# Layer 1's two norms: diagonals ahead of weight remainders, context sums later on VectorE, and one run of rope transposes one group later

## The chip, the cores and the metric

One NeuronCore of a Trainium2 chip runs the whole program. The metric is the device time of one execution in microseconds (us). TensorE is called PE here, its loading of the stationary operand PEld, VectorE DVE, ScalarE ACT, GpSimd POOL, and SyncE, which issues the loads of the weights, SP.

## The reference, cut to what matters

A two-layer transformer block on 256 tokens ("x") and 256 context tokens ("ctx"), width 1024, is followed by two layers of a second kind. The change touches only the first block, between layer 0's feed-forward part and layer 1's.

```
def rms_norm(x, g):
    y = xf * lax.rsqrt(jnp.mean(xf * xf, axis=-1, keepdims=True) + NORM_EPS)
    return (y * g.astype(jnp.float32)).astype(x.dtype)
...
for l in range(DEPTH):
    update_ctx = l < DEPTH - 1
    h = rms_norm(x, g_mix[l]) * (1 + sc1) + sh1
    hc = rms_norm(ctx, g_mix[l]) * (1 + csc1) + csh1
    qa, ka, va, fb, qc, kc, vc = mixer_inputs(h, w_in[l], q_norm[l], k_norm[l], rope)
    qac, kac, vac, fbc, qcc, kcc, vcc = mixer_inputs(hc, w_in[l], q_norm[l], k_norm[l], None)
    ...
    x = x + gt1 * (o @ w_out[l])
    x = x + gt2 * swiglu(rms_norm(x, g_ffn[l]) * (1 + sc2) + sh2, w_gate[l], w_up[l], w_down[l])
    if update_ctx:
        ...
        ctx = ctx + cgt2 * swiglu(rms_norm(ctx, g_ffn[l]) * (1 + csc2) + csh2, w_gate[l], w_up[l], w_down[l])
```

## The kernel before

Activations lie in four tiles of 128 rows: X is tiles 0 and 1, C (context) tiles 2 and 3. Every float32 product is made as three matmuls: ACT copies a unit of weights (128x2048) into a rounded leading part `wh`, DVE subtracts it from `raw` and gives the remainder `wl` (`rest`, L1979), and PE adds hi*hi, hi*lo and lo*hi. `wh` and `wl` have two places each, `raw` has three. Each engine runs its own list of instructions in the order of the program; semaphores tie them together.

`split_ahead(ahead)` on DVE makes the remainders that are not yet made, up to `ahead` units beyond those used. It is called at chosen places, so a remainder's place in DVE's order is written by hand. ACT has a function of the same name for the leading parts (L1464).

A norm goes as follows. ACT squares and sums each half row (L1449), POOL adds the halves and takes the power -1/2 (`inv_sqrt`, L2806, L2812, L2814), and DVE scales an identity by it (`make_diag`, L2036). PE multiplies the rows by that diagonal, which transposes and normalizes them at once (`turn_rows`, L960). ACT writes the leading part `hTh` (L1749) and DVE the value and the remainder `hTl` (`rows`, L2098 and L2102), four pairs of chunks for X (s = 0) and four for C (s = 1). The next products read `hTh` and `hTl` chunk by chunk.

At the end of layer 0's feed-forward part (`ffn`), `gated_down` multiplies the last partial sums by the gate (L2622) on DVE. For an X tile DVE also adds the product to the residual (L2628); for a C tile POOL does that in `add_gated` (L2793), four adds, of which the first two wait for tile 2's products and the last two for tile 3's. In POOL's order all four stand ahead of every step of the C tiles' roots. Tile 3's products are not made in `ffn`: they are put aside in `in_norm` and made at a place inside `norm`.

Layer 1's projection (`proj_last`) has four blocks on PE: X with the "x" weights, C with "kv", X with "c", X with "v". A block has two units of weights and two tiles, so four groups of 12 matmuls, (0, 0), (0, 1), (1, 0), (1, 1), written (unit, tile). The dictionary beside a block says what PE does in front of a group. The turning of C's rows stands in front of group (1, 1) of the block "x". `turn_roped(n)` waits for DVE's n-th roped tile (L2325, L2327; L2333 for the two copied ones), then transposes it (L1029), and ACT copies it out (L1477), in its own order also ahead of the next weights' leading part.

`wout` in layer 1 has two halves; its DVE side delivers the groups with `deliver` (L2474, L2477). `deliver(t, hf, gated, between)` calls `between` after the multiplication and ahead of the add. The norm behind it ("norm1b", l = 1) turns tile 0 through all chunks first, then tile 1.

Of the kernel before, what the change touches and what calls it, by code (L numbers as in the profile page):

```python
# [31 lines left out]
SPLIT = 2  # L32
# [106 lines left out]
def build_program(nc, a, consts, out):  # L139
    ctx = ExitStack()  # L140
    with ctx:
# [289 lines left out]
        X, C = (0, 1), (2, 3)  # L431
# [250 lines left out]
        block = ctx.enter_context(nc.Block())  # L682
# [123 lines left out]
        def _(pe):  # L806
# [277 lines left out]
            def proj_last(l):  # L1084

                first, at = n_roped[0], c.now(evac_act)
                freed_at = dict(x=(at + 1, at + 2), kv=(at + 7, at + 8), c=(at + 9, at + 10), v=(at + 11, at + 12))
                pj[0] = 0

                def turn_roped(n, lo=0):  # L1090
                    pe.wait_ge(roped_ready, first + n + 1)
                    turn((512 - lo) // P, lambda x: roped[:, n % 2, lo + P * x:lo + P * x + P])

                def turn_context(n):
                    pe.wait_ge(evac_act, at + 3 + 2 * n)
                    turn(1, lambda x: kctx[:, n, :])

                def both(f, *args):
                    f(*args[0])
                    f(*args[1])  # L1100

                def block(tiles, name, in_front, fresh=None):
                    wide((unit[0], unit[0] + 1),
                         [(lambda n, t=t: (hTh[:, n, P * t:P * t + P], hTl[:, n, P * t:P * t + P]), 0, 512)
                          for t in tiles], 512, evac_act, in_front=in_front, fresh=fresh, free_at=freed_at[name])
                    unit[0] += 2

                block(X, "x", {(1, 1): lambda: turn_rows("norm1", l, 1, by_tile=False)}, ("norm1", l, 0))
                block(C, "kv", {}, ("norm1", l, 1))
                block(X, "c", {(0, 1): lambda: both(turn_context, (0,), (1,)), (1, 0): lambda: turn_roped(0),  # L1110
                               (1, 1): lambda: turn_roped(1)})
                block(X, "v", {(0, 1): lambda: both(turn_roped, (2, 384), (3, 384)), (1, 1): lambda: turn_roped(4)})
                turn_roped(5)
                n_roped[0] += 6
                c.next(evac_act, 12)
# [837 lines left out]
        def _(dve):  # L1953
# [15 lines left out]
            def split_ahead(ahead=SPLIT):  # L1969

                while n_split[0] < min(n_used[0] + ahead, barriers[passed[0]]):
                    rest(splits[n_split[0]][0], 0)
                    n_split[0] += 1
# [58 lines left out]
            def make_diag(s, tiles=(0, 1)):  # L2032

                for t in [2 * s + n for n in tiles]:
                    dve.wait_ge(rstd_ready, c.next(rstd_ready))
                    dve.tensor_scalar(diag[:, t, :], ident[:, :], rstd[:, t:t + 1], None, ALU.mult)\  # L2036
                        .then_inc(diag_ready, 1)
# [25 lines left out]
            in_norm = []  # L2063

            def norm(streams, which, l, step):


                def chunk_rows(s, ks):

                    at = slice(SEQ * s, SEQ * s + SEQ)  # L2070
                    for k in ks:
                        kk, x = k // 4 * 2 + k % 2, k % 4 // 2
                        value = value_slot(kk)[:, SEQ * x:SEQ * x + SEQ]
                        dve.wait_ge(hTh_ready, c.next(hTh_ready))
                        if kk in from_act(step, l, s):
                            dve.wait_ge(hval_ready, c.next(hval_ready))
                        else:
                            own(dve.tensor_scalar(value, ps[norm_banks(step, l, s)[kk]][:, SEQ * x:SEQ * x + SEQ],
                                                  scl[:, l, which, k, s:s + 1], mod[:, l, 3 * which, k, s:s + 1],
                                                  ALU.mult, ALU.add), value_made)  # L2080
                        own(dve.tensor_tensor(hTl[:, k, at], value, hTh[:, k, at].bitcast(F32), ALU.subtract), hT_ready)  # L2081

                def rows(s, pairs):

                    at = slice(SEQ * s, SEQ * s + SEQ)
                    for kk in pairs:
                        hi = hTh[:, 2 * kk:2 * kk + 2, at]
                        if kk in from_act(step, l, s):
                            slot = value_slot(kk)
                            c.next(hTh_ready, 2)  # L2090
                            dve.wait_ge(hval_ready, c.next(hval_ready, 2))
                        else:
                            slot = hval[:, 0, :]
                            dve.wait_ge(hTh_ready, c.next(hTh_ready, 2))
                            p_ = ps[norm_banks(step, l, s)[kk]]
                            for x in range(2):
                                k = 2 * kk + x
                                dve.tensor_scalar(slot[:, SEQ * x:SEQ * x + SEQ], p_[:, SEQ * x:SEQ * x + SEQ],  # L2098
                                                  scl[:, l, which, k, s:s + 1], mod[:, l, 3 * which, k, s:s + 1],
                                                  ALU.mult, ALU.add).then_inc(dve_chain, 1)  # L2100
                            dve.wait_ge(dve_chain, c.next(dve_chain, 2))
                        own(dve.tensor_tensor(hTl[:, 2 * kk:2 * kk + 2, at], slot.rearrange("p (k n) -> p k n", k=2),  # L2102
                                              hi.bitcast(F32), ALU.subtract), hT_ready)

                if (step, l) == ("norm1", 0):
                    chunk_rows(0, range(4))
                    ada_take(*ADA_HEAD[2], 1)
                    ada_keep(*ADA_HEAD[2])
                    make_diag(1)
                    chunk_rows(1, (0, 1))  # L2110
                    ada_take(*ADA_HEAD[3], 2)
                    chunk_rows(1, (2, 3))
                    split_ahead(2)
                    ada_keep(*ADA_HEAD[3], 5)
                    chunk_rows(0, range(4, 8))
                    chunk_rows(1, range(4, 8))
                    return
                for s in range(streams):
                    if (step, l) == ("norm1b", 1):
                        make_diag(s, (1,))  # L2120
                    split_ahead(1)
                    if step == "norm1" or s:
                        make_diag(s)
                    if step == "norm1" and s:
                        n_used[0] += 1
                        split_ahead()
                    if step == "norm1" and s == 0:
                        in_norm.pop()()
                    rows(s, (0, 1))
                    if step == "norm1" and s == 0:  # L2130
                        split_ahead(2)
                    if (step, l, s) == ("norm1b", 0, 0):
                        in_norm.pop()()
                    rows(s, (2, 3))
                    split_ahead(2)

            def low_pairs(pairs, banks, at, scale):
# [343 lines left out]
            def wout(tiles, gated):  # L2481
                if gated:
                    pj[0] = 0
                for hf in range(2):
                    n_used[0] += 1
                    if hf == 0:
                        split_ahead()
                    early_root = gated and len(tiles) == 2
                    if hf == 1:
                        split_ahead()  # L2490
                    for t in tiles:
                        if hf == 1 and t == 1 and early_root:
                            deliver(t, hf, gated, lambda: make_diag(0, (0,)))
                            continue
                        if hf == 1 and t == 2:
                            make_diag(0)
                        if hf == 1 and t == 3:
                            in_norm.append(lambda: deliver(3, 1, gated))
                            continue
                        deliver(t, hf, gated)  # L2500
                    n_used[0] += 1
                    if hf == 0:
                        split_ahead()

            def ffn(l):
# [149 lines left out]
                n_used[0] += 33  # L2655
                gated_down(range(2))
                if nt == 4:
                    split_ahead(1)
                    gated_down([2])
                    in_norm.append(lambda: gated_down([3]))  # L2660
                c.next(silu_ready, 22)
# [362 lines left out]
```

## Time and profile before

| | |
|---|---|
| median of 3 runs | 1533.42 us (1532.98 to 1533.55) |
| the profiled execution's own time | 1534.14 us |
| its span in the profile | 1532.4 us |
| mean granted clock of PE | 0.994 |
| PE busy | 1483.2 us (97%) |
| DVE busy | 1080.7 us (71%) |
| ACT busy | 682.5 us (45%) |
| POOL busy | 146.6 us (10%) |

The busy time of an engine is what its instructions took, without the waits between them. The granted clock is a share of full speed: 1.00 is 2.4 GHz and 0.50 is 1.2 GHz. A time like 623.61 is counted from the span's start. In a timeline the number behind an instruction in brackets is how long the engine stood idle before it, and what released it.

### The profile page before, as it was taken

The numbers are of one execution on the slowest core, as the hardware profiler recorded it, in microseconds if no ns is written. First come the engines' busy times: TensorE is split into PE (matmuls) and PEld (weight loads), VectorE is DVE, ScalarE is ACT, GpSimd is POOL, SyncE is SP. The second block draws the span as 40 slices with busy tenths as digits, with TensorE's granted clock in tenths as the row PEclk, the third lists the DMA queues.
The fourth block names the chain that finished last, engine by engine and source line by source line (L and its number), as shares of the span: only waits on it lengthen the run. The fifth ranks groups of instructions, "written<-read, shape, count | busy, mean of one in ns | idle before, by whom it ended". The sixth has DMA issues, their size and how long they took to land.

```text
span 1532.4 us, 23109 instructions
## 1 busy us (share of the span) xinstructions
PE 1483.2 (97%) x9099; PEld 1242.5 (81%) x9099; DVE 1080.7 (71%) x1613; ACT 682.5 (45%) x1075; POOL 146.6 (10%) x151
## 2 busy tenths in 40 slices
PE   6999999999999999999899999999999999999998
PEld 3775679878888888765799998789988988898896
DVE  2748645778888786888566668688866777976566
ACT  3446825221121211648443334645555656455563
POOL 1210102000000000320100000321000111200002
PEclk9999999999999999999999999999999999999999
DMA  8526423454445633344355554645533455463442
GB/s 335 201 90 217 108 81 112 158 176 148 142 162 204 236 134 110 119 156 111 110 165 193 182 183 149 194 158 175 162 111 112 165 163 180 146 192 115 131 137 87
DMA packets 171533, 237.94 MB, mean 155 GB/s; under 512 B 9084, under 2 KB 118692, under 8 KB 171304
## 3 DMA queue, kind: packets, MB, share of 16 engines
q1 hardware_dynamic: 171432, 236.55, 47.5%
q8 instruction: 69, 1.13, 0.3%
q14 instruction: 32, 0.26, 0.1%
HBM read 235.48 MB, written 1.05 MB: 154 GB/s over the span
## 4 chain that ended last, share of the span: by engine, by line
PE 84%; DVE 8%; ACT 3%; issue 2%; DMA 1%; POOL 1%; SPq 0%; POOLq 0%; DVEq 0%; ACTq 0%
PE psum L826 24%; PE psum L828 23%; PE psum L827 23%; PE psum L1129 3%; PE psum L1162 3%; PE psum L1149 3%; DVE wl L1979 2%; PE psum L841 1%; PE psum L960 1%; PE psum L1029 1%; DVE smax L2382 1%; ACT wh L1464 1%; PE psum L1203 1%; DMA raw<-in_w_ada 1%; DVE roped L2264 0%
## 5 line engine op out<-in xcount | busy, mean ns | idle before, releaser
L1979 DVE TENSOR_TENSOR wl<-raw,wh 128x2048 fp32r<-128x2048 f32 (+2 forms) x172 | 389.3, 2263 | 169.7 <-ACT wh L1464 103.2
L826 PE MATMUL psum<-hTh,wh 128*128 128x256 f32 (+1 forms) x1376 | 430.0, 313 | 4.7 <-DVE hTl L2102 3.2
L828 PE MATMUL psum<-hTh,wl 128*128 128x256 f32 (+1 forms) x1376 | 423.1, 308 | 0.0
L827 PE MATMUL psum<-hTl,wh 128*128 128x256 f32 (+1 forms) x1376 | 423.1, 307 | 0.0
L1867 ACT ACTIVATE wh<-raw 128x2048 fp32r<-128x2048 f32 x62 | 118.9, 1918 | 371.6 <-PE psum L828 371.6
L826 PEld LDWEIGHTS psum<-hTh,wh 128*128 128x128 f32 x1376 | 262.2, 191 | 23.1 <-issue 6.6
L827 PEld LDWEIGHTS psum<-hTl,wh 128*128 128x128 f32 x1376 | 262.4, 191 | 13.4 <-issue 0.7
L828 PEld LDWEIGHTS psum<-hTh,wl 128*128 128x128 f32 x1376 | 262.3, 191 | 12.7
L1464 ACT ACTIVATE wh<-raw 128x2048 fp32r<-128x2048 f32 (+2 forms) x110 | 206.3, 1876 | 109.0 <-PE psum L828 97.7
L826 PE MATMUL psum<-wh,hTh 128*128 128x512 f32 (+2 forms) x544 | 213.6, 393 | 8.6 <-DVE hTl L2081 4.1
L828 PE MATMUL psum<-wh,hTl 128*128 128x512 f32 (+2 forms) x544 | 209.5, 385 | 0.0
L827 PE MATMUL psum<-wl,hTh 128*128 128x512 f32 (+2 forms) x544 | 209.2, 385 | 0.0
L826 PEld LDWEIGHTS psum<-wh,hTh 128*128 128x128 f32 x544 | 103.1, 190 | 33.4 <-issue 8.4
L828 PEld LDWEIGHTS psum<-wh,hTl 128*128 128x128 f32 x544 | 103.1, 190 | 18.7
L827 PEld LDWEIGHTS psum<-wl,hTh 128*128 128x128 f32 x544 | 103.4, 190 | 17.1
L826 PE MATMUL psum<-wh,ffh 128*128 128x512 f32 x264 | 104.9, 397 | 0.1
L827 PE MATMUL psum<-wl,ffh 128*128 128x512 f32 x264 | 102.9, 390 | 0.0
L828 PE MATMUL psum<-wh,ffl 128*128 128x512 f32 x264 | 102.9, 390 | 0.0
L2382 DVE TENSOR_REDUCE smax<-psum 128x2 f32<-128x1024 f32 (+3 forms) x68 | 61.9, 910 | 44.0 <-PE psum L1134 21.5
L2538 DVE TENSOR_TENSOR scr<-psum,scr 128x512 f32<-128x512 f32 x108 | 70.5, 686 | 19.0 <-PE psum L828 18.7
L1639 ACT ACTIVATE work<-psum 128x512 f32<-128x512 f32 (+1 forms) x104 | 55.1, 565 | 41.0 <-PE psum L1149 40.9
L1624 ACT ACTIVATE work<-psum,shift 128x256 f32<-128x256 f32 (+4 forms) x118 | 64.4, 555 | 19.1 <-DVE shift L2384 16.6
(223 smaller groups left out, 1803.4 us busy)
## 6 DMA issues: line engine op xcount, KB each, us to landing
raw<-in_w_in SPq DMA_DIRECT2D x54, 1024.0 KB, 5.0
raw<-in_w_ada SPq DMA_DIRECT2D x24, 1024.0 KB, 5.2
raw<-in_w_gate SPq DMA_DIRECT2D x22, 1024.0 KB, 5.1
raw<-in_w_up SPq DMA_DIRECT2D x22, 1024.0 KB, 5.8
raw<-in_w_down SPq DMA_DIRECT2D x22, 1024.0 KB, 4.9
qkT<-in_w_ada SPq DMA_DIRECT2D x16, 1024.0 KB, 7.2
raw<-in_w_in SPq DMA_DIRECT2D x16, 768.0 KB, 4.3
vals<-in_w_ada SPq DMA_DIRECT2D x8, 1024.0 KB, 6.4
```

The costliest lines, as they stand in the source:

```text
L826: pe.matmul(o, left[0], right[0], start=first, stop=False)
L827: pe.matmul(o, left[0], right[1], start=False, stop=False)
L828: return pe.matmul(o, left[1], right[0], start=False, stop=last)
L1129: mm = pe.matmul(o[:, x, g * nk:g * nk + nk], u["q"][g][x], u["k"][g][x], start=g * nk % 512 == 0, stop=True, skip_group_check=True)
L1149: mm = pe.transpose(o[:, P * x:P * x + P], u["score"][:, f:f + P], ident[:, :])
L1464: act.activation(wh[:, w % SPLIT, 0:m], raw[:, u % RING, 0:m], ACT.Copy).then_inc(hi_ready, 1)
L1624: act.activation(u["score"][:, x * u["w"]:x * u["w"] + u["w"]], u["logits"][:, x, :], ACT.Exp, bias=shift[:, s, x:x + 1], scale=SCALE, acc ...
L1639: act.activation(flat[:, 512 * n:512 * n + m], ps[TURN[(u["turn0"] + n) % 2]][:, 0:m], ACT.Copy)\
L1867: act.activation(wh[:, w % SPLIT, :], raw[:, u % RING, :], ACT.Copy).then_inc(hi_ready, 1)
L1979: dve.tensor_tensor(wl[:, w % SPLIT, 0:m], raw[:, u % RING, 0:m], wh[:, w % SPLIT, 0:m].bitcast(F32), ALU.subtract).then_inc(lo_ready, 1)
L2382: link(dve.tensor_reduce(smax[:, s, :], u["logits"], AX.X, ALU.max))
L2538: dve.tensor_tensor(y, ps[down_bank(l, i, x)], y, ALU.add).then_inc(ysum_done, 1)
```

## The change

Four places of DVE's list and one of PE's differ, all of them of layer 1's two norms and of its projection.

1. End of layer 0's `ffn`: the remainder of the first "x" unit, which stood ahead of tile 2's gated products, is replaced there by the diagonal of tile 0.
2. `norm`, ("norm1", 1), s = 0: the diagonal of tile 1 comes first, then that remainder. Tile 3's gated products move from ahead of the first two pairs of X's rows to behind all four pairs. C's two diagonals stay behind them.
3. Layer 1's `wout`, second half: the remainder of the first gate unit is no longer made ahead of the two deliveries.
4. `norm`, ("norm1b", 1): that remainder now stands ahead of the diagonal of tile 1, behind the deliveries.
5. PE, `proj_last`: `turn_roped(1)` moves from the front of group (1, 1) of the block "c" to the front of group (0, 0) of the block "v", one group later.

No instruction is added or removed on any engine, and no load.

```diff
@@ proj_last, PE @@
                 block(X, "c", {(0, 1): lambda: both(turn_context, (0,), (1,)), (1, 0): lambda: turn_roped(0),
-                               (1, 1): lambda: turn_roped(1)})
-                block(X, "v", {(0, 1): lambda: both(turn_roped, (2, 384), (3, 384)), (1, 1): lambda: turn_roped(4)})
+                               })
+                block(X, "v", {(0, 0): lambda: turn_roped(1), (0, 1): lambda: both(turn_roped, (2, 384), (3, 384)), (1, 1): lambda: turn_roped(4)})
@@ norm, DVE @@
                 for s in range(streams):
+                    if step == "norm1" and s == 0:
+                        make_diag(s, (1,))
+                    split_ahead(1)
                     if (step, l) == ("norm1b", 1):
                         make_diag(s, (1,))
-                    split_ahead(1)
-                    if step == "norm1" or s:
+                    if s:
                         make_diag(s)
                     if step == "norm1" and s:
                         n_used[0] += 1
                         split_ahead()
-                    if step == "norm1" and s == 0:
-                        in_norm.pop()()
                     rows(s, (0, 1))
                     if step == "norm1" and s == 0:
                         split_ahead(2)
                     if (step, l, s) == ("norm1b", 0, 0):
                         in_norm.pop()()
                     rows(s, (2, 3))
+                    if step == "norm1" and s == 0:
+                        in_norm.pop()()
                     split_ahead(2)
@@ wout, DVE @@
                     if hf == 1:
-                        split_ahead()
+                        split_ahead(1 if early_root else SPLIT)
@@ ffn, DVE @@
                 gated_down(range(2))
                 if nt == 4:
-                    split_ahead(1)
+                    make_diag(0, (0,))
                     gated_down([2])
                     in_norm.append(lambda: gated_down([3]))
```

## Rows read from the trace of the kernel before

**Rows 1.** The page, part 1: PE's busy time, share of the span, instructions

```profile
PE 1483.2 (97%) x9099; PEld 1242.5 (81%) x9099; DVE 1080.7 (71%) x1613; ACT 682.5 (45%) x1075; POOL 146.6 (10%) x151
```

**Rows 2.** Timeline of PE, 595 to 662: start, us, what, [idle before]

```profile
623.61 0.71 PE L960 MATMUL psum<-qkT,resid 128*128 128x128 f32 x4 [0.70 <-DVE qkT L2036]
624.84 3.39 PE L960 MATMUL psum<-qkT,resid 128*128 128x128 f32 x28 [0.51 <-DVE qkT L2036]
628.66 0.47 PE L826 MATMUL psum<-wh,hTh 128*128 128x512 f32 x1 [0.43 <-DVE hTl L2102]
...
637.28 3.73 PE L960 MATMUL psum<-qkT,resid 128*128 128x128 f32 x32
```

**Rows 3.** Timeline of DVE, 590 to 656

```profile
619.23 2.29 DVE L1979 TENSOR_TENSOR wl<-raw,wh 128x2048 fp32r<-128x2048 f32 x1
...
622.63 2.15 DVE L2036 TENSOR_SCALAR qkT<-ident,rstd 128x128 f32<-128x128 f32 x2
624.70 1.27 DVE L2622 TENSOR_TENSOR scr<-psum,gates 128x512 f32<-128x512 f32 x2
626.70 0.99 DVE L2098 TENSOR_SCALAR work<-psum,scl,mod 128x256 f32<-128x256 f32 x2 [0.72 <-ACT hTh L1749]
...
633.54 1.42 DVE L2102 TENSOR_TENSOR hTl<-work,hTh 128x512 fp32r<-128x512 f32 x2
...
636.01 0.95 DVE L2036 TENSOR_SCALAR qkT<-ident,rstd 128x128 f32<-128x128 f32 x1 [0.73 <-POOL rstd L2814]
```

**Rows 4.** Timeline of POOL, 590 to 656

```profile
620.10 1.47 POOL L2812 TENSOR_TENSOR ss<-ss 128x1 f32<-128x1 f32 x1 [0.83 <-ACT scr L1449]
...
622.20 2.49 POOL L2793 TENSOR_TENSOR resid<-resid,scr 128x512 f32<-128x512 f32 x2
625.46 2.51 POOL L2793 TENSOR_TENSOR resid<-resid,scr 128x512 f32<-128x512 f32 x2 [0.77 <-DVE scr L2622]
632.80 0.22 POOL L2806 TENSOR_SCALAR ss<-ss 128x1 f32<-128x1 f32 x1 [4.84 <-ACT scr L1449]
...
635.93 0.96 POOL L2916 MEMSET gates<- 128x1024 f32 x1
```

**Rows 5.** Timeline of ACT, 590 to 656

```profile
625.65 1.93 ACT L1749 ACTIVATE hTh<-psum,mod,scl 128x256 fp32r<-128x256 f32 x4 [5.70 <-PE psum L960]
```

**Rows 6.** Timeline of PE, 644 to 690: the roped tiles' transposes

```profile
664.69 0.66 PE L1029 MATMUL psum<-ident,roped 128*128 128x128 f32 x4 [1.17 <-DVE roped L2327]
...
676.36 0.66 PE L1029 MATMUL psum<-ident,roped 128*128 128x128 f32 x4
```

**Rows 7.** Timeline of DVE, 644 to 690

```profile
669.83 0.23 DVE L2333 COPY roped<-rs 128x128 f32<-128x128 f32 x1
...
672.42 1.52 DVE L2316 TENSOR_TENSOR rsin<-rs,rope 128x256 f32<-128x256 f32 x1
...
676.01 0.29 DVE L2327 TENSOR_TENSOR roped<-rcos,rsin 128x128 f32<-128x128 f32 x1
676.34 0.43 DVE L2316 TENSOR_TENSOR rsin<-rs,rope 128x256 f32<-128x256 f32 x1
```

**Rows 8.** Timeline of DVE, 735 to 775: layer 1's wout and its norm

```profile
753.05 0.68 DVE L2474 TENSOR_TENSOR work<-psum,gates 128x512 f32<-128x512 f32 x1
...
758.98 0.28 DVE L2036 TENSOR_SCALAR qkT<-ident,rstd 128x128 f32<-128x128 f32 x1 [1.77 <-POOL rstd L2814]
```

**Rows 9.** Timeline of PE, 735 to 775

```profile
756.65 5.56 PE L960 MATMUL psum<-qkT,resid 128*128 128x128 f32 x32 [2.42 <-DVE qkT L2036]
```

**Rows 10.** Windows: length, PE busy (instructions), granted clock, DMA share, GB/s

```profile
757.70:761.10 3.40, 3.40 (x18) 0.50 0.01 5
761.10:764.50 3.40, 2.06 (x17) 1.00 0.00 0
...
973.00:976.20 3.20, 1.43 (x9) 0.99 0.00 1
976.20:983.00 6.80, 6.21 (x17) 0.50 0.55 158
```

## Prediction, made before the changed kernel ran

> **What bounds the kernel now.** I read the page first: PE is busy for 1483.2 of 1532.4 us [rows 1], so a reordering can only win back, or add, idle time of PE, and what its clock costs. Then the list of PE's waits, and for each place that the diff touches the timelines of PE, DVE, POOL and ACT side by side. The reader is to see four idle times. At layer 1's first norm PE waits 0.70 and 0.51 us for X's diagonals and 0.43 for the first remainder of the rows [rows 2]. Turning C's rows at 637.28 needs no wait [rows 2]; its second diagonal ended only at 636.96 [rows 3]. At the second roped tile PE waits 1.17 [rows 6], at the second norm 2.42 [rows 9]. That is all there is to win.
>
> Nothing is added or removed, so every term is a shift. Times are in the clock of the trace of before.
>
> **First norm, X's side.** PE would be free at 622.9 (623.61 less 0.70) [rows 2]. DVE is free at 619.23 [rows 3]; the first diagonal then takes its place there, and tile 2's two products follow it, done by 620.9 (two take 1.27 [rows 3]). POOL's sum at 620.10 took 1.47 us, because it ended only with the remainder that DVE ran from 619.23 to 621.52 [rows 3, 4]. With products out of PSUM in that place, the root of tile 1 is ready at about 621.0 and the second diagonal ends by 622.3, even if POOL's first add (1.25 us each [rows 4]) holds it up, as the two diagonals took 2.15 beside such adds [rows 3]. Both waits of PE go, and its turning starts at 622.9.
>
> What is late next is DVE. Before, ACT began 0.81 us after the second tile's turning began (625.65 against 624.84), and DVE's rows 1.05 later at 626.70 [rows 2, 3, 5]. Now ACT begins at 623.95 and the rows could begin at 625.0. But the remainder (2.29) starts only at 622.3, while POOL's second add runs to about 623.4. I found no row of a weights' remainder behind such an add. The nearest is the 128x256 operation at 672.42, 1.52 us where its like takes 0.43 [rows 7]: held 1.1 us. Bounds: not held, rows from 625.0; held, remainder from 623.4, rows from 625.7. I take 625.7, since both operands lie in SBUF in either case. PE's first product comes 1.96 after the rows' start (628.66 less 626.70) [rows 2, 3], at 627.6 instead of 628.66. So far 1.1 us won (bound 1.7).
>
> The Trainium skill, page "SBUF — State Buffer", section "Who interferes with whom", says that a DVE instruction with two SBUF inputs and a GpSimd instruction that reads SBUF exclude each other for the whole instruction, whoever is first. By that rule the remainder is held and the norm's sum is the 3.3 us below; if it did not hold here it would be 2.6.
>
> **First norm, C's side.** This is where I expect the loss. Tile 3's two products stood at 624.70 [rows 3]; POOL's last two adds ran from 625.46 to 627.97 and then POOL sat idle 4.84 us, until ACT came to C's squares [rows 4]. Now the products stand behind all four pairs of rows. The four pairs and the remainder between them took from 626.70 to 634.96, 8.26 us [rows 3]. From 625.7 they end at 634.0. The products run 634.0 to 635.2, the two adds 634.7 to 637.2 (they began 0.76 after the products began). Only then do C's root steps start on POOL, as all four adds stand ahead of them. From POOL's first root step at 632.80 to C's second diagonal at 636.01 it was 3.2 us, part of it waiting for ACT's squares; with all but the last square done I take 2.6. That is 639.8, and the diagonal takes 0.95 beside POOL's memset, as it did [rows 3, 4]: ready at 640.7.
>
> PE comes to this turning 8.62 us after its first product (637.28 less 628.66) [rows 2], so at 636.2. It waits for both diagonals, 4.5 us in all with a few transposes between, and starts the second tile at 640.75. Two of the 32 transposes are done by then (0.2 us), so PE is 640.75 - 0.2 - 637.28 = 3.3 us behind where it was. Bound by the other value above: 2.6. Queued behind DVE's diagonals are the remainder of the first "kv" unit and C's rows, and behind ACT's last square the leading part of that unit. They slip about as PE does: PE reaches "kv" at 644.0 + 2.7 = 646.7, the remainder is done near 643, C's first pair near 645. No further wait, and no recovery: later work on all engines is released by PE.
>
> **PE's clock.** Before, an idle 2.42 us was followed by 3.4 us at clock 0.50 (1.2 GHz), and 1.8 us idle within 3.2 by 6.8 us at 0.50 [rows 9, 10]. A new idle time of 4.5 us should do the same. At 0.50 PE loses half of the stretch, 1.7 or 3.4 us, less what falls into the waiting itself. I take 2.0, bounds 0 and 3.4.
>
> **Rope transposes one group later.** The wait of 1.17 [rows 6] goes, as PE runs the group in front of it. But DVE is busy nearly without a gap from there on, and PE meets it again: the third and fourth roped tiles are ready at 670.06 (669.83 + 0.23), the fifth at 676.30 [rows 7], and PE took the fifth at 676.36 without idling [rows 6]. Coming earlier, it waits there. ACT's copying-out of the moved tile now stands ahead of the last leading part of "v", but that remainder on DVE was behind the fourth roped tile anyway. Sum 0; bounds: +0.3, if POOL's cosines get in ahead of that remainder, and -1.17, if the whole wait were won.
>
> **Second norm.** Without the remainder in front of it, the first delivery starts when its group is done, 2.8 us ahead of PE's end at 754.23, near 751.5 instead of 753.05 [rows 8, 9]. The first diagonal waits for DVE's second multiplication and comes at 755.0, so PE starts at 755.4 and not at 756.65 [rows 9]. The second add ends at 756.05 instead of 757.2 (758.98 less 1.77) [rows 8]. Then, however, the moved remainder runs from 756.05 to 758.35, and POOL's sum for tile 1, due near 756.9, lies under it exactly as the one at 620.10 did [rows 4]. Its root and the diagonal end at 759.4, against 759.26 before [rows 8]. PE now has two waits, 1.2 and 2.2 us, and starts tile 1 where it did. Won: 0 to 0.6, the clock during tile 1 (0.50 before [rows 10]) deciding. Bounds: -1.1 (POOL not held: diagonal at 758.4, no slow clock) and +1.7 (more idle time, a slow stretch that reaches into the gate products). I take 0.
>
> **Sum.** 3.3 + 2.0 + 0 + 0 = +5.3 us. The profiled execution's own 1534.14 (span 1532.4 and 1.7 around it) becomes 1539.4; it lies 0.72 above the median of the runs, 1533.42, which becomes 1538.7.
>
> **The rivals.**
> - *C's diagonals late, but the clock stays full or falls inside the wait.* 2.6 to 3.3 us, less up to 1.1 from the second norm: +1.5 to +3.3, about 1535.9. For it: 1.34 us idle within 3.40, at the second norm's rows, was followed by no fall [rows 10]. Against: the wait is three times as long.
> - *The other side: the products are early enough.* The place is tile 3's products on DVE. If DVE came to them by 629.5, the second diagonal would be ready by 636.2 and PE would not wait; by 630.6 it breaks even. Then 1.1 is won here, 1.25 at the second norm and up to 1.17 at the rope: 1533.42 - 3.5 = 1529.9. Against: hard durations from 625.0 on give 633.3.
> - *The rule of the lock does not bind the remainder.* The rows begin at 625.0, the norm costs 2.6: +4.6, 1538.0, in the range of the forecast. The section named above speaks against it.
> - *A second slow stretch* in the second norm or both: +7.8, 1541.2.
>
> **How the numbers follow.** About 0.2% (3.07 us) is what a measurement of this kernel can tell from no change. Forecast with its slow clock, the lock or not: 0.69, slower by over 0.2%. First rival 0.19, of it 0.16 within 0.2% and 0.03 slower. The other side 0.08, of it 0.05 faster by over 0.2% and 0.03 within. Second slow stretch 0.04, slower. So 0.05 faster, 0.19 same, 0.76 slower. The range goes from 2.6 with no clock cost less 1.1 (1534.9) to 3.3 + 3.4 + 1.7 less 0.6 (1541.2).
>
> **What would show it.** Right: PE idle twice in front of C's turning, some 4 us, released by DVE's diagonals; POOL's last two adds near 635; a granted clock of 0.50 soon after; no wait at the second roped tile, but smaller ones at the third to fifth; POOL's sum under the remainder near 757. Wrong: C's turning without a wait, or a projection that ends earlier relative to the last "down" product than before.

## The result, and the profile after

The changed kernel is slower: 1536.81 us median of 11 runs (1535.66 to 1537.94) against 1531.67 (11 runs) of the kernel before beside it, a ratio of 1.0032 (95% interval 1.0024 to 1.0040). That is +4.9 us, 3.7 to 6.1 by the interval. The forecast was +5.3 us and 1538.7. It was made on runs of before with a median of 1533.42; those beside the changed kernel lie 1.75 lower, and the difference of the medians is 5.1.

The two profiled executions are only 1.8 us apart (spans 1532.4 and 1534.2; own times 1534.14 and 1535.96). The one of before had more stretches at clock 0.50 than the one of after had behind the changed part: 3.4 us from 757.7 and 6.8 from 976.2, against 3.4 from 961.8. So the two are compared stage by stage, not by their spans. The stretch from 757.7 lies inside the second norm, which matters for one of the stages below.

First the timeline of PE at the first norm, which answers to [rows 2].

```profile
623.11 3.73 PE L960 MATMUL psum<-qkT,resid 128*128 128x128 f32 x32
...
627.72 0.47 PE L826 MATMUL psum<-wh,hTh 128*128 128x512 f32 x1 [0.88 <-DVE hTl L2102]
...
638.95 0.71 PE L960 MATMUL psum<-qkT,resid 128*128 128x128 f32 x4 [2.46 <-DVE qkT L2036]
...
640.94 5.00 PE L960 MATMUL psum<-qkT,resid 128*128 128x128 f32 x28 [1.27 <-DVE qkT L2036]
```

X's transposes run in one piece, without the 0.70 and 0.51 of before. The first product comes 0.94 earlier by the span, and 1.30 earlier against the feed-forward part, which lies 0.36 later in this execution. Then PE stands idle 2.46 and 1.27 us in front of C's turning, where it did not wait before, and the last 28 transposes take 5.00 us where X's 28 took 3.39. Now DVE, which answers to [rows 3]. In the changed file the lines from `norm` on are two higher or so: L2624 is L2622 of before, on POOL L2795 is L2793, L2814 is L2812 and L2816 is L2814.

```profile
619.59 0.29 DVE L2036 TENSOR_SCALAR qkT<-ident,rstd 128x128 f32<-128x128 f32 x1
...
621.34 1.30 DVE L2036 TENSOR_SCALAR qkT<-ident,rstd 128x128 f32<-128x128 f32 x1
622.56 3.38 DVE L1979 TENSOR_TENSOR wl<-raw,wh 128x2048 fp32r<-128x2048 f32 x1
625.86 0.98 DVE L2098 TENSOR_SCALAR work<-psum,scl,mod 128x256 f32<-128x256 f32 x2
...
634.05 1.29 DVE L2624 TENSOR_TENSOR scr<-psum,gates 128x512 f32<-128x512 f32 x2
638.61 0.29 DVE L2036 TENSOR_SCALAR qkT<-ident,rstd 128x128 f32<-128x128 f32 x1 [3.27 <-POOL rstd L2816]
639.94 0.94 DVE L2036 TENSOR_SCALAR qkT<-ident,rstd 128x128 f32<-128x128 f32 x1 [1.04 <-POOL rstd L2816]
```

The remainder behind the second diagonal took 3.38 us instead of 2.29. Tile 3's products run at 634.05, and the two diagonals of C end at 638.9 and 640.9. Counted from tile 0's first product, as the feed-forward part lies 0.36 later here, they come 0.36 earlier in the time of before. POOL, which answers to [rows 4], shows what lies between them.

```profile
620.46 0.20 POOL L2814 TENSOR_TENSOR ss<-ss 128x1 f32<-128x1 f32 x1 [0.82 <-ACT scr L1449]
...
621.27 2.52 POOL L2795 TENSOR_TENSOR resid<-resid,scr 128x512 f32<-128x512 f32 x2
634.82 2.52 POOL L2795 TENSOR_TENSOR resid<-resid,scr 128x512 f32<-128x512 f32 x2 [11.03 <-DVE scr L2624]
637.43 0.22 POOL L2808 TENSOR_SCALAR ss<-ss 128x1 f32<-128x1 f32 x1
...
639.34 0.57 POOL L2816 TENSOR_TENSOR rstd<-ss,mhalf 128x1 f32<-128x1 f32 x1
```

POOL waited 11.03 us for DVE's products and began C's first root step at 637.43, 4.6 later than before (4.3 counted from tile 0's product). The windows of PE show the clock (columns: length, busy with instructions, granted clock, DMA share, GB/s).

```profile
637.00:641.00 4.00, 0.77 (x5) 0.99 0.00 0
641.00:644.40 3.40, 3.40 (x16) 0.51 0.20 39
644.40:648.00 3.60, 3.60 (x24) 1.00 0.98 364
```

At the second norm, [rows 9]:

```profile
760.61 2.05 PE L960 MATMUL psum<-qkT,resid 128*128 128x128 f32 x16 [1.18 <-DVE qkT L2036]
764.56 2.05 PE L960 MATMUL psum<-qkT,resid 128*128 128x128 f32 x16 [1.90 <-DVE qkT L2036]
...
768.29 0.35 PE L826 MATMUL psum<-hTh,wh 128*128 128x256 f32 x1 [1.68 <-DVE hTl L2102]
```

One wait of 2.42 became two, 1.18 and 1.90, with the clock full this time. POOL's sum for tile 1 lay under the moved remainder:

```profile
759.08 0.19 POOL L2814 TENSOR_TENSOR ss<-ss 128x1 f32<-128x1 f32 x1 [1.48 <-ACT scr L1449]
...
761.99 1.55 POOL L2814 TENSOR_TENSOR ss<-ss 128x1 f32<-128x1 f32 x1 [2.06 <-ACT scr L1449]
```

### The profile page after: what moved, and what is told of

It is laid out like the page before. It is cut to its first block, busy times and chain, and to the rows that moved or that the text cites. A ratio compares the mean times of both kernels' runs of the same rounds, so it can differ in the third digit from the quotient of the medians.

```text
span 1534.2 us, 23109 instructions
## 1 busy us (share of the span) xinstructions
PE 1483.1 (97%) x9099; PEld 1242.9 (81%) x9099; DVE 1080.7 (70%) x1613; ACT 683.6 (45%) x1075; POOL 145.1 (9%) x151
## 3 DMA queue, kind: packets, MB, share of 16 engines
HBM read 235.48 MB, written 1.05 MB: 154 GB/s over the span
## 4 chain that ended last, share of the span: by engine, by line
PE 84%; DVE 8%; ACT 2%; issue 2%; POOL 2%; DMA 1%; SPq 0%; POOLq 0%; DVEq 0%; ACTq 0%
PE psum L826 24%; PE psum L828 23%; PE psum L827 23%; PE psum L1129 3%; PE psum L1162 3%; PE psum L1149 3%; DVE wl L1979 2%; PE psum L841 1%; PE psum L960 1%; PE psum L1029 1%; DMA raw<-in_w_ada 1%; DVE smax L2384 1%; PE psum L1203 1%; POOL work L2950 0%; PE psum L1134 0%
```

## The experiments

The profiles are compared by three lengths, each between two starts read from the timelines of one execution: A, from the first gated product of tile 0 on DVE (613.42 in before) to the context's transposes on PE (657.20), which is the first norm and the projection's first half; B, from there to the last roped tile's transposes (679.62); C, from PE's last values of layer 1's first attention that it idled 0.43 for (731.14) to the second norm's first product (763.56). All in us; the time is the median, the ratio is to the runs of the kernel before on the same chip, with its 95% interval. Each length is read from a single execution, so where a row's C holds a stretch of slow clock and another's does not, they differ by that too. That is so for before (32.42) and all_but_late_sums (32.06).

| kernel | A | B | C | time | ratio |
|---|---|---|---|---|---|
| before | 43.78 | 22.42 | 32.42 | | |
| changed | 48.35 | 22.25 | 31.93 | 1536.81 | 1.0032 (1.0024 to 1.0040) |
| late_sums_alone | 49.29 | 22.38 | 31.90 | 1538.70 | 1.0042 (1.0028 to 1.0056) |
| all_but_late_sums | 45.80 | 22.28 | 32.06 | 1534.18 | 1.0010 (1.0001 to 1.0019) |
| rope_alone | 43.73 | 22.30 | 31.91 | 1532.15 | 0.9998 (0.9989 to 1.0008) |
| second_norm_alone | 43.73 | 22.38 | 31.94 | 1531.39 | 1.0001 (0.9992 to 1.0010) |
| filled_wait | 46.76 | 22.28 | 31.94 | 1535.11 | 1.0018 (1.0009 to 1.0028) |
| filled_first_wait | 48.50 | 22.25 | 31.93 | 1537.18 | 1.0031 (1.0021 to 1.0042) |
| filled_before_bank | 44.59 | 22.25 | 31.93 | 1532.16 | 1.0003 (0.9994 to 1.0012) |
| second_norm_diag_first | 44.55 | 22.29 | 30.85 | 1532.53 | 1.0002 (0.9993 to 1.0012) |
| remainder_between | 42.98 | 22.25 | 30.86 | 1531.59 | 0.9991 (0.9982 to 0.9999) |
| products_after_two_pairs | 44.22 | 22.25 | 30.89 | 1531.08 | 0.9997 (0.9988 to 1.0006) |
| remainder_between_filled | 43.00 | 22.32 | | 1528.95 | 0.9985 (0.9976 to 0.9994) |

The last has no C: its waits at the second norm are filled.

### The parts one at a time

**late_sums_alone**, on the kernel before:

```diff
-                    if step == "norm1" and s == 0:
-                        in_norm.pop()()
                     rows(s, (0, 1))
...
                     rows(s, (2, 3))
+                    if step == "norm1" and s == 0:
+                        in_norm.pop()()
```

> The kernel before with one edit: the context's last gated products (tile 3) behind all four pairs of X's rows. Nothing else of the change. My theory (late context sums make POOL's adds, C's roots and C's two diagonals late): the rows still begin near 626.7, the products run at about 635.0, POOL's last two adds at 635.7 to 638.2, the second diagonal of C ends near 641.7, PE waits some 4.4 us in front of C's turning, and a slow stretch of its clock costs up to 1.7 more: +4.4 to +6.1 us, clearly slower. Rival (the loss comes from the moved remainders or the rope transposes): no wait in front of C's turning and a time within 0.1% of before.

Timeline of PE of that kernel:

```profile
624.79 0.71 PE L960 MATMUL psum<-qkT,resid 128*128 128x128 f32 x4 [0.72 <-DVE qkT L2036]
626.01 3.39 PE L960 MATMUL psum<-qkT,resid 128*128 128x128 f32 x28 [0.51 <-DVE qkT L2036]
...
640.98 0.71 PE L960 MATMUL psum<-qkT,resid 128*128 128x128 f32 x4 [2.47 <-DVE qkT L2036]
642.97 4.73 PE L960 MATMUL psum<-qkT,resid 128*128 128x128 f32 x28 [1.27 <-DVE qkT L2036]
```

This one move makes two waits of 3.74 us, lengthens A by 5.51, and is the whole loss and more: +6.4 us by its ratio (4.3 to 8.6), at or a little over the upper end of the 4.4 to 6.1 expected. Before it stand the two short waits for X's diagonals that the rest of the change removes.

**all_but_late_sums** is the changed kernel with that move undone.

```diff
                     rows(s, (2, 3))
-                    if step == "norm1" and s == 0:
-                        in_norm.pop()()
...
+                    if step == "norm1" and s == 0:
+                        in_norm.pop()()
                     rows(s, (0, 1))
```

> The changed kernel with the context's last gated products back ahead of X's rows. My theory: no wait in front of C's turning, clock full there; the first product at the place it had before (the 1.3 us won by the early diagonals are used up by the products, 1.3 us on DVE), the second norm 0.5 us earlier, the rope 0.2: 0 to -0.8 us against before, which is about no difference. Rival (the moved remainders cost as well): slower than before by 1 us or more.

The wait at C's turning is gone, and the time falls from 1.0032 to 1.0010. But I expected 1.0000 or less, and the interval leaves just that out: by the ratio it is +1.5 us (0.2 to 2.9), which is what the rival, that the moved remainders cost as well, had asked for. A is 2.02 longer than before. PE's timeline and windows:

```profile
623.14 3.73 PE L960 MATMUL psum<-qkT,resid 128*128 128x128 f32 x32
629.84 0.47 PE L826 MATMUL psum<-wh,hTh 128*128 128x512 f32 x1 [2.97 <-DVE hTl L2102]
```

```profile
627.00:630.70 3.70, 0.86 (x4) 1.00 0.86 283
630.70:634.10 3.40, 3.40 (x10) 0.50 0.00 1
```

The first product is 16.02 behind tile 0's product instead of 15.24. DVE's timeline says why: the first remainder of the rows took 1.58 us where it takes 0.69, since POOL's last two adds ran from 626.65. That is 0.8 of the 2.0. Timeline of DVE, and of POOL:

```profile
628.11 1.58 DVE L2102 TENSOR_TENSOR hTl<-work,hTh 128x512 fp32r<-128x512 f32 x1
```

```profile
626.65 2.49 POOL L2795 TENSOR_TENSOR resid<-resid,scr 128x512 f32<-128x512 f32 x2 [2.83 <-DVE scr L2624]
```

And the waits, 0.70, 0.51 and 0.43 in before (1.64 together), are now one of 2.97, after which the clock fell to 0.50 for 3.4 us.

**rope_alone** and **second_norm_alone**, each on the kernel before:

```diff
-                               (1, 1): lambda: turn_roped(1)})
-                block(X, "v", {(0, 1): ...
+                               })
+                block(X, "v", {(0, 0): lambda: turn_roped(1), (0, 1): ...
```

> The kernel before with turn_roped(1) one group later and nothing else. My theory (DVE bounds this stretch, the wait is met again): the wait of 1.17 us at the second roped tile goes, and comes back as waits on the next remainder, on the fourth or on the fifth roped tile; the last roped tile's transposes come 0 to 0.2 us earlier. Rival (the whole wait is won): they come 1.2 us earlier.

```diff
                     if hf == 1:
-                        split_ahead()
+                        split_ahead(1 if early_root else SPLIT)
...
-                    if (step, l) == ("norm1b", 1):
-                        make_diag(s, (1,))
                     split_ahead(1)
+                    if (step, l) == ("norm1b", 1):
+                        make_diag(s, (1,))
```

> The kernel before with the edits of layer 1's wout and second norm only (first gate unit's remainder behind the two deliveries and ahead of tile 1's diagonal). My theory: PE waits twice, 1.2 and 1.9 us, instead of once for 2.42; POOL's sum for tile 1 takes about 1.5 us under the remainder; the first gate product comes 0.5 us earlier where the clock stays full, and not earlier where it falls. Rival: without the remainder in front, the whole 1.25 us by which the first diagonal comes earlier is won.

With rope_alone B shrinks by 0.12 us of the 1.17. Its PE timeline has the wait again, in front of two units of weights:

```profile
666.81 0.60 PE L1029 MATMUL psum<-ident,roped 128*128 128x128 f32 x4
667.70 0.50 PE L826 MATMUL psum<-wh,hTh 128*128 128x512 f32 x1 [0.29 <-DVE wl L1979]
...
674.11 0.50 PE L826 MATMUL psum<-wh,hTh 128*128 128x512 f32 x1 [0.24 <-DVE wl L1979]
```

The second norm wins nothing, where I had expected 0.5 us at full clock. Against rope_alone, whose second norm is that of before and ran at full clock, C is 31.94 to 31.91. PE's timeline of rope_alone there:

```profile
757.44 2.05 PE L960 MATMUL psum<-qkT,resid 128*128 128x128 f32 x16 [2.43 <-DVE qkT L2036]
760.10 2.05 PE L960 MATMUL psum<-qkT,resid 128*128 128x128 f32 x16 [0.61 <-DVE qkT L2036]
```

The 0.49 by which the changed kernel's C is shorter than that of before is the slow stretch in the profile of before. In second_norm_alone POOL's sum for tile 1 took 1.54 us:

```profile
756.23 1.54 POOL L2812 TENSOR_TENSOR ss<-ss 128x1 f32<-128x1 f32 x1 [2.06 <-ACT scr L1449]
```

### The clock by itself

**filled_wait**, on the changed kernel, in `turn_rows`. It adds matmuls into a bank that nobody reads, so it only tests the clock.

```diff
+                    if (step, l, s) == ("norm1", 1, 1) and i < 2:
+                        for _ in range((10, 5)[i]):
+                            pe.matmul(ps[1][:, :], hTh[:, 0, 0:P], hTh[:, 0:2, 0:SEQ], start=True, stop=True, ...)
                     pe.wait_ge(diag_ready, diag0[0] + 2 * s + n + 1)
```

> The changed kernel with 15 extra matmuls of 512 columns into a bank that nobody reads, 10 in front of C's first transposes and 5 in front of the second tile's, so that PE is at work during most of the 3.7 us that it waited there. They add work and change no result. My theory (of the loss, part is the slow stretch of PE's clock after the wait): the granted clock stays full after 640, the 28 transposes take 3.4 us instead of 5.0, the start of the block kv and all that follows come some 1.7 us earlier than in the changed kernel. Rival (the clock plays no part, only the late diagonals): same time as the changed kernel, or slower by what the extra matmuls push.

```profile
636.29 2.43 PE L958 MATMUL psum<-hTh 128*128 128x512 f32 x10
...
638.93 0.71 PE L964 MATMUL psum<-qkT,resid 128*128 128x128 f32 x4 [0.21 <-DVE qkT L2040]
639.40 1.39 PE L958 MATMUL psum<-hTh 128*128 128x512 f32 x5
640.92 3.39 PE L964 MATMUL psum<-qkT,resid 128*128 128x128 f32 x28
```

The 28 transposes start at the same time as in the changed kernel, 27.2 behind tile 0's product, and take 3.39 instead of 5.00. A falls from 48.35 to 46.76, by a kernel that does more work. So of the 4.57 by which A had grown in these executions, 2.98 is waiting and 1.59 the clock. The time agrees, but does not show it by itself: the ratio goes from 1.0032 to 1.0018, some 2 us, and the two intervals (1.0024 to 1.0040, 1.0009 to 1.0028) overlap.

**filled_first_wait** was to do the same for the 2.97 of all_but_late_sums, but has its matmuls on the wrong side of the wait.

```diff
                         if fresh and n % 2 == 0:
                             step, l, s0 = fresh
+                            if fresh == ("norm1", 1, 0) and (hf, n, k) == (0, 0, 0):
+                                for _ in range(12):
+                                    pe.matmul(bank(1)[:, :], identr[:, :], wmaskr[:, 0:2, :], start=True, stop=True, ...)
```

> The kernel with all of the change but the late context products, plus 12 extra matmuls of 512 columns (2.7 us) in front of the first product, where that kernel waited 2.97 us in one piece and its clock fell for 3.4 us. Theory (that kernel's 0.1% over before comes from the clock alone: the same idle time as before, gathered into one piece): the clock stays full and the time comes down by up to 1.7 us to that of before, within 0.5 us. Rival (something else in the moved remainders costs it): the time stays where it was, 1 to 2 us above before.

PE waited ahead of the extra matmuls, not behind them, since the block's bank is the one from which the first rows are read:

```profile
630.29 4.19 PE L1010 MATMUL psum<-wmaskr,identr 128*128 128x512 f32 x12 [2.92 <-issue]
```

They ran for the most part at half clock (the granted clock was 0.69 in the mean from 630.2 to 634.4), and A grew by 2.7 against all_but_late_sums. It decides nothing but shows the price of filler in the wrong place. **filled_before_bank** calls the same 12 matmuls ahead of `bank(banks[n])`.

> As filled_first_wait, but with the 12 extra matmuls ahead of the wait for the bank, which is where that kernel stood idle; there they ran behind the wait and only added 2.7 us of work. Theory (the 0.1% of the kernel without late products is PE's clock): no fall of the clock near 631, PE idle about 0.3 us in front of the first product, and C's transposes and the block kv come 1.3 to 1.7 us earlier than in that kernel: the time is that of before within 0.5 us or under it. Rival: the time stays 1 to 2 us above before although the clock is full.

```profile
629.37 0.47 PE L831 MATMUL psum<-wh,hTh 128*128 128x512 f32 x1 [0.21 <-DVE hTl L2109]
```

A is 44.59, 1.21 less than without, and the time 1.0003: not told from before. Nor is it told from the 1.0010 without filler by the times alone, whose intervals overlap; what shows the effect is A. The remaining 0.8 is POOL holding DVE's remainder. The fall of the clock after that wait is not certain, though: second_norm_diag_first has the same edits at the first norm and the same wait of 2.97, and its windows read

```profile
627.00:630.70 3.70, 1.31 (x6) 1.00 0.85 278
630.70:634.10 3.40, 3.34 (x15) 1.00 0.00 0
```

with A at 44.55.

### Towards a version that beats both

**second_norm_diag_first** is all_but_late_sums with the diagonal of tile 1 ahead of the remainder in the second norm.

```diff
-                    split_ahead(1)
                     if (step, l) == ("norm1b", 1):
                         make_diag(s, (1,))
+                    split_ahead(1)
```

> The kernel with all of the change but the late context products, and in the second norm the diagonal of tile 1 ahead of the first gate unit's remainder instead of behind it. Theory (POOL's sum is held by the remainder, which is why the earlier first diagonal won nothing): POOL's sum takes 0.2 us instead of 1.55, the diagonal of tile 1 comes 1.3 us earlier, the first gate product 1.2 us earlier. Rival (ACT's copying is the bound): the first gate product comes at the same place.

```profile
754.67 0.19 POOL L2814 TENSOR_TENSOR ss<-ss 128x1 f32<-128x1 f32 x1 [1.48 <-ACT scr L1449]
...
757.59 0.19 POOL L2814 TENSOR_TENSOR ss<-ss 128x1 f32<-128x1 f32 x1 [2.06 <-ACT scr L1449]
```

The sum takes 0.19 and C is 30.85, 1.08 less than in the changed kernel. ACT's copying was not the bound. In the total it is not told from before: its first norm still costs 0.8, and its times spread from 1529.85 to 1535.92 us, the slowest of them at the lowest mean granted clock (0.993 against 0.997 in the fastest).

**remainder_between** adds an order for the first norm in which nothing of POOL's runs while X's diagonals are made:

```diff
                     make_diag(0, (0,))
+                    split_ahead(1)
+                    make_diag(0, (1,))
                     gated_down([2])
-                    in_norm.append(lambda: gated_down([3]))
+                    gated_down([3])
```

> A version that might beat both: X's first diagonal, the remainder, X's second diagonal, then all four context products, then the rows; the second norm with the diagonal first; the rope transposes as in the change. By the reasons so far: POOL's sum for tile 1 waits under the remainder but its root is ready at 623.0, before POOL's adds; the rows begin at about 625.8, but POOL's four adds run beside them and hold two of DVE's remainders up to 0.9 us each; no wait for C's diagonals. First product between 627.8 and 629, that is 0 to 1.2 us won there, 1.2 in the second norm, 0.15 at the rope: 1.3 to 2.5 us under the kernel before. Rival: the adds hold DVE more than that, or the wait in one piece slows the clock, and it only equals before.

Timeline of DVE:

```profile
620.34 2.29 DVE L1979 TENSOR_TENSOR wl<-raw,wh 128x2048 fp32r<-128x2048 f32 x1
623.36 0.29 DVE L2036 TENSOR_SCALAR qkT<-ident,rstd 128x128 f32<-128x128 f32 x1 [0.73 <-POOL rstd L2814]
623.56 2.48 DVE L2620 TENSOR_TENSOR scr<-psum,gates 128x512 f32<-128x512 f32 x4
...
626.98 1.63 DVE L2102 TENSOR_TENSOR hTl<-work,hTh 128x512 fp32r<-128x512 f32 x1
```

A is 0.80 under before, C 1.05 under rope_alone's 31.91 (the second norm of before at full clock); the adds held one remainder of the rows (1.63). The ratio is 0.9991, just clear of 1: 1.4 us (0.2 to 2.8) where the two lengths promise 1.9 and I had expected 1.3 to 2.5. The windows of its profile show PE's clock at 0.50 for 6.8 us after the second norm's four waits (1.18, 0.61, 1.88 and 0.82).

```profile
761.00:765.10 4.10, 2.23 (x19) 1.00 0.48 143
765.10:771.90 6.80, 5.98 (x29) 0.50 0.27 76
```

**products_after_two_pairs** is the same, with tile 3's products behind the first two pairs of X's rows.

```diff
                     rows(s, (0, 1))
                     if step == "norm1" and s == 0:
+                        in_norm.pop()()
                         split_ahead(2)
```

> X's first diagonal, the remainder, X's second diagonal and tile 2's products in the feed-forward part; tile 3's products behind the first two pairs of X's rows; the second norm with the diagonal first. It asks from which point the lateness of tile 3's products decides. By my chain they start near 628.7 instead of 634.0, POOL's adds end near 632, C's second diagonal is ready near 635.8, before PE comes to it: no wait in front of C's turning. But the second remainder and the third pair slip by 1.3 us, so PE waits up to 1.3 in front of the second unit's group. First product 1.2 to 1.8 us earlier, that wait back: 1 to 2 us under before in all, like the version with the products ahead of the rows. Rival (any product behind rows delays C's diagonals): a wait in front of C's turning of over 1 us.

The first product comes at 627.02, 13.40 behind tile 0's, 1.8 us earlier than in before, and PE then waits 1.65 in front of the second unit. C's turning shows no wait of its own but takes 4.09 instead of 3.73: with the products at 628.66, the second diagonal (from 637.25, PE's turning from 637.54) is just late, so in this order they are about at the point from which they decide. POOL's last two adds took 4.57 us instead of 2.5, one of them held by a remainder. A comes out 0.44 above before, and the ratio of 0.9997 is half a us (from 1.8 under to 0.9 over), where I had expected 1 to 2 us under.

**remainder_between_filled** is remainder_between with 23 extra matmuls in PE's waits (5 ahead of the first norm's first product; 5, 2, 8 and 3 ahead of the waits of the second norm, in this manner):

```diff
+                    if (step, l) == ("norm1b", 1) and i in (0, 4):
+                        fill(4, 2 if i else 5)
                     pe.wait_ge(diag_ready, diag0[0] + 2 * s + n + 1)
```

> The version remainder_between with 23 extra matmuls of 512 columns (0.22 us each) in PE's waits of the two norms: 5 ahead of the first product, in the second norm 5 and 2 in front of the two tiles' transposes, 8 and 3 in front of the first and the third pair of rows. They change no result. Theory (idle time gathered at the second norm slows PE's clock for 3.4 or 6.8 us in some executions): no slow stretch near 760 in any profile, the median 1 to 2.5 us under that of remainder_between and the spread of its times smaller. Rival (the extra matmuls run past the waits and delay what follows, or the clock seldom fell there): the same median or a higher one.

```profile
750.00:755.00 5.00, 5.00 (x29) 1.00 0.04 15
755.00:760.00 5.00, 4.71 (x30) 1.00 0.11 23
760.00:766.00 6.00, 6.00 (x46) 1.00 0.45 159
```

1528.95 us, 0.9985 (0.9976 to 0.9994): the lowest ratio of all, 2.3 us under before and 7 under the changed kernel. Against remainder_between without filler it is 0.9 us by the ratios, with intervals that overlap, so the gain of 1 to 2.5 that I expected is not shown; its profile has no slow stretch at the second norm. Its spread (1527.31 to 1532.45) is no smaller than that of the version without filler (1529.62 to 1534.30), so I was wrong there.

## Why the prediction was right, step by step

- **X's side of the first norm**: right. Both waits for X's diagonals went; the remainder was held by POOL's add, 3.38 us, where the sum had the held value. The first product came 1.30 earlier, 1.1 was forecast. The rule that the prediction weighed, from the Trainium skill, page "SBUF — State Buffer", section "Who interferes with whom", that such a DVE instruction and a GpSimd one exclude each other, agrees with it: 622.56 + 3.38 is 2.2 us behind the end of POOL's second add at 623.8, about the remainder's own 2.29.
- **C's side**: right, in place, order and size. Less the 0.36 of this execution, the products ran at 633.7 (634.0 forecast), the adds to 637.0 (637.2), and the second diagonal was ready at 640.5 (640.7). Waiting adds 2.98 to A (3.3 forecast). The 0.3 too much is in part a misread row: four transposes of the first tile run ahead of the second diagonal (x4 in [rows 2] and above), not two, so 0.4 us of work was done by then and not 0.2. late_sums_alone shows that this move does it, and all_but_late_sums that without it the wait is gone. As forecast, nothing behind it recovers the loss.
- **The clock**: right in these executions, 1.59 by filled_wait against 2.0. Only one stretch of 3.4 us fell. The row that the term was read from was a weaker ground than it seemed, though: the wait of 2.42 at the second norm was followed by clock 0.50 in the profile of before, but the same wait by full clock in rope_alone (2.43, above) and in late_sums_alone (2.42, 16 transposes in 2.05). The fall behind C's late diagonals stands in both unfilled profiles that have them, so the chance of 0.69 for it was borne out, but by two executions.
- **The rope transposes**: right. 0.12 us of 1.17 was won; the rest is met again. The sum had 0. The wait came back only in small part at a roped tile (the transposes of the third and fourth took 0.53 us in the changed kernel instead of 0.38) and not at the third or fifth as I listed, but for the most part at the two units of weights (0.30 and 0.21 in the changed kernel), the second because POOL's cosines held that remainder to 3.28 us, the mechanism that the bound of +0.3 named.
- **The second norm**: right in its mechanism. POOL's sum took 1.55 under the remainder and the gain of 1.24 at tile 0 was worth nothing at the first product at full clock (C 31.93 against 31.91); second_norm_diag_first wins 1.08 by exchanging two calls. Against the profile of before, whose tile 1 ran at 0.50, the changed kernel's C is 0.49 shorter, inside the 0 to 0.6 forecast. Which of the two is won hangs on the clock, as the prediction said.
- **Sum**: 2.98 + 1.59 - 0.17 + 0.0 = +4.4 us from the profiles, against +4.9 (3.7 to 6.1) measured and +5.3 forecast. The forecast was in the clock of one execution with two slow stretches of its own; that is most of why the spans differ by 1.8 only. The second norm's term alone leaned on it.
- The rival of the other side, products early enough, would have needed them by 629.5 to 630.6. products_after_two_pairs has them at 628.66, and C's turning already takes 0.36 longer, so in that order the point was put too late. What its chain lacked is that a remainder of DVE can hold POOL's adds: they took 4.57 us there instead of 2.5, and the second diagonal ended at 638.2 instead of by 636.2.

What stays open is where and how often the clock falls. After the wait of all_but_late_sums (2.97 us, 2.92 in filled_first_wait) it fell in two of the three profiles that have it unfilled, and not in second_norm_diag_first. The mean granted clock of every run is on record and says a little more. It averages 0.9944 for all_but_late_sums against 0.9961 for before beside it, 0.9956 against 0.9960 for filled_before_bank, 0.9952 against 0.9958 for filled_wait, and 0.9949 for the changed kernel (for the runs of before beside that one it was not kept, so the other values of before stand in). By my estimate 0.001 of the mean over 1530 us is 3 us at clock 0.50, so at most 1.5 us lost, less where PE was idle anyway. That makes up to 2.6 us for all_but_late_sums, enough for its whole +1.5, and 1.4 to 1.8 for the changed kernel against the 1.59 above. But it does not say where in the program the clock fell, single runs of one kernel differ by up to 0.005, and filled_wait is only 0.0003 above the changed kernel by it. So the split of the 1.0010 between the clock and the 0.8 us of DVE's held remainder stays open.

## What to carry to other kernels

Before moving a step behind others on its engine, follow what it releases on the other engines to its last reader: here 1.3 us of DVE's work had 4.8 us of slack on POOL, and the move took 9.0 (from 624.70 to 633.7 in the time of before). A remainder put into a wait is not free when the wait is for GpSimd and the remainder keeps GpSimd from its operands; put it behind the step that waits. And a wait that is won by running something else first is won only if the engine that was waited for has time to spare; here DVE was busy without a gap, and PE met it again a few us later.

## What the runs showed of the hardware that I had not expected

Idle time of PE has a second price, and it is not the same in every execution. In before, 0.70, 0.51 and 0.43 us of idle time within 5.8 us left the clock at 1.00. One wait of 2.97 was followed by 3.4 us at 0.50 in one profile (2.92 in a second), and by full clock in a third. One of 2.42 was followed by 0.50 in before and by full clock in two other profiles. Whether it is the amount of idle time or the way it lies that decides was not tested: no two runs have the same amount in one piece and in several.

Matmuls whose result is thrown away, put in front of the wait, took 1.59 us off the first norm of the changed kernel (15 of them) and 1.21 off that of all_but_late_sums (12 of them). The same 12 on the wrong side of the wait made it 2.7 us longer. In the total of the program none of these gains is clear of noise by itself.
